# A hybrid decoder trunk on eight cores: the product of zeros goes, the gate sums get 64 rows, the mask's product becomes fp32r

### Which function is being tuned?

```python
u = rmsnorm(h, norm_g); z = u @ w_in
y_rg  = rglru(...)                    # gated linear recurrence
y_fox = forgetting_attention(...)     # softmax attention with a decay
y_ml  = mlstm(...)                    # matrix memory, in chunks of 128
h = h + concat(y_rg, y_fox, y_ml) @ w_out
h = h + sigmoid(rmsnorm(h) @ w_ple_gate) * (p @ w_ple)

# forgetting attention: c = cumsum(log sigmoid(f)) per head
s = q @ k.T * scale + c[q_pos] - c[k_pos]
s = where(k_pos <= q_pos, s, -inf)
y = softmax(s) @ v

# mlstm, the state that the last chunk sees
C = sum over earlier chunks of (w[s] * k[s]) outer v[s]
n = sum over earlier chunks of  w[s] * k[s]
```

### What does the change do?

Four edits, which go together in pairs. The product by zeros is gone, and the first head's first product in the bank has the start flag instead; the second head's first product has none. The gate sums are now products of 64 rows, of `ones_r` by the whole 64 rows of `sums_r`. For that GpSimd clears `sums_r` ahead of its 17th own chunk (`j == 16`), once the recurrence is through; SyncE's row DMAs wait for the clearing (`s_sz`), and no longer for `s_rd`. The identity and the mask get copies in fp32r, made by VectorE behind the copy of the ones, and the mask's product takes these; TensorE's first scores wait for three copies, where they waited for one.

```diff
-        zeros = cst[0:1, :, :].rearrange("p i c -> p (i c)")[:, 1:P + 1]
-        ones_r = at("ones_r", [P, P], FR, o)
+        ones_r, ident_r, mask_r = [at(n, [P, P], FR, o + 512 * i) for i, n in enumerate(("ones_r", "ident_r", "mask_r"))]
+        s_sz = sem("last_rows_cleared")
                 elif kind == "row":
                     sp.wait_ge(s_gd, GD_ROWS)
-                    sp.wait_ge(s_rd, RD * RG_T)
+                    sp.wait_ge(s_sz, 1)
             for j in range(len(OWN_STEPS)):
                 i = j % OWN_RING
+                if j == 16:
+                    g.wait_ge(s_rd, RD * RG_T)
+                    g.memset(sums_r[:, :, :].bitcast(F32), 0.0).then_inc(s_sz, 1)
                 g.wait_ge(l_own[i], 16 * (j // OWN_RING + 1))
             def scores(p):
-                    pe.wait_ge(s_or, 1)
+                    pe.wait_ge(s_or, 3)
...
-                        two = slice(FOX_D * e, FOX_D * e + 2)
-                        mm(S_BANKS[e][:, half(c)], ones_r[two, :], sums_r[two, p, half(c)], start=False, stop=(c == 0))
+                        d = slice(FOX_D * e, FOX_D * (e + 1))
+                        mm(S_BANKS[e][:, half(c)], ones_r[d, :], sums_r[d, p, half(c)], start=False, stop=(c == 0))
                 for e in range(2):
-                    mm(S_BANKS[e][:, OWN0:], ident, mask, start=False, stop=True).then_inc(s_sc, 1)
+                    mm(S_BANKS[e][:, OWN0:], ident_r[:, :], mask_r[:, :], start=False, stop=True).then_inc(s_sc, 1)
             def state(q, b):
-                if b == 0:
-                    mm(pC[:, 0:2 * CV], zeros, vt[unit % 2][0:1, :, :].rearrange("p h e -> p (h e)"), start=True,
-                       stop=False)
                 for i in range(2):
-                    last = mm(pC[:, i * CV:(i + 1) * CV], kw[unit % 2][:, i, :], vt[unit % 2][:, i, :], start=False,
-                              stop=(b == OWN - 1 and i == 1))
+                    last = mm(pC[:, i * CV:(i + 1) * CV], kw[unit % 2][:, i, :], vt[unit % 2][:, i, :],
+                              start=(b == 0 and i == 0), stop=(b == OWN - 1 and i == 1))
                 if b == 0:
                     dve.wait_ge(s_oin, 2)
                     v.tensor_copy(ones_r[:, :], ones).then_inc(s_or, 1)
+                    v.tensor_copy(ident_r[:, :], ident).then_inc(s_or, 1)
+                    v.tensor_copy(mask_r[:, :], mask).then_inc(s_or, 1)
```

### What does the profiler show before the change?

The page is one execution under the profiler, slowest core; times in us unless marked ns, Lnnn a source line. Parts: engine busy times, 40 slices in busy tenths (PEclk is TensorE's granted clock), DMA queues, the critical chain, the costliest instruction groups (busy, mean ns, idle before and its releaser), DMA issues. The chain is left out here.

```text
span 379.0 us, 4832 instructions; the slowest of 8 cores (374.6 to 379.0 us)
## 1 busy us (share of the span) xinstructions
PE 361.7 (95%) x1765; PEld 283.1 (75%) x1765; DVE 209.4 (55%) x382; ACT 194.1 (51%) x344; POOL 91.0 (24%) x91
## 2 busy tenths in 40 slices
PE   0999999999999999999989999999999999999995
PEld 0888887768875777777767888888888857567884
DVE  2744472625698964882535102423314679777876
ACT  3656662443946835745730102411516578676675
POOL 0100185712000046510000000066385000122520
PEclk9999999999999999999999999999999999999998
DMA  6989964301120221200520000932141896264841
GB/s 179 312 278 299 318 221 110 111 29 53 30 57 0 55 86 56 84 1 2 136 85 2 0 2 30 251 88 83 55 133 49 235 293 194 84 195 140 270 147 56
DMA packets 24391, 45.55 MB, mean 120 GB/s; under 512 B 2864, under 2 KB 3760, under 8 KB 24368
## 3 DMA queue, kind: packets, MB, share of 16 engines
q1 hardware_dynamic: 23664, 44.56, 39.3%
q10 hardware_dynamic: 704, 0.69, 0.6%
HBM read 44.64 MB, written 0.52 MB: 119 GB/s over the span
## 5 line engine op out<-in xcount | busy, mean ns | idle before, releaser
L475 POOL CAST own_h<-own_raw 128x512 fp32r<-128x512 f32 x40 | 28.0, 699 | 247.6 <-DMA own_raw<-in_w_own 192.6
L489 PE MATMUL pA<-main_h,xh 128*128 128x512 f32 x188 | 78.4, 417 | 1.9 <-DVE main_l L1310 1.6
L491 PE MATMUL pA<-main_h,xl 128*128 128x512 f32 x188 | 73.7, 392 | 0.0
L490 PE MATMUL pA<-main_l,xh 128*128 128x512 f32 x188 | 73.3, 390 | 0.0
L1310 DVE TENSOR_TENSOR main_l<-main_raw,main_h 128x512 fp32r<-128x512 f32 x82 | 57.9, 741 | 12.8 <-ACT main_h L949 12.3
L477 POOL TENSOR_TENSOR own_l<-own_raw,own_h 128x512 fp32r<-128x512 f32 x40 | 55.9, 1397 | 3.2
L949 ACT ACTIVATE main_h<-main_raw 128x512 fp32r<-128x512 f32 x82 | 47.4, 624 | 14.0 <-DMA main_raw<-in_w_all 13.6
L489 PEld LDWEIGHTS pA<-main_h,xh 128*128 128x128 f32 x188 | 35.3, 188 | 10.9 <-DVE main_l L1310 4.4
L491 PEld LDWEIGHTS pA<-main_h,xl 128*128 128x128 f32 x188 | 35.3, 188 | 7.8
L490 PEld LDWEIGHTS pA<-main_l,xh 128*128 128x128 f32 x188 | 35.4, 188 | 6.6 <-issue 0.7
L489 PE MATMUL pA<-xh,main_h 128*128 128x512 f32 x64 | 27.4, 428 | 0.0
(11 more groups left out here) (358 smaller groups left out, 705.0 us busy)
## 6 DMA issues: line engine op xcount, KB each, us to landing
main_raw<-in_w_all SPq DMA_DIRECT2D x40, 256.0 KB, 6.2
own_raw<-in_w_own SPq DMA_DIRECT2D x36, 256.0 KB, 2.7
main_raw<-in_w_out SPq DMA_DIRECT2D x24, 256.0 KB, 4.6
xraw<-in_xT SPq DMA_DIRECT2D x16, 256.0 KB, 8.2
xn<-in_x SPq DMA_DIRECT2D x8, 512.0 KB, 8.7
main_raw<-in_w_own SPq DMA_DIRECT2D x12, 256.0 KB, 5.0
late_raw<-in_w_gate SPq DMA_DIRECT2D x10, 256.0 KB, 6.7
main_raw<-in_w_gate SPq DMA_DIRECT2D x6, 256.0 KB, 8.6
```

The source lines that it names most:

```text
L475: g.tensor_copy(own_h[i][:, :], own_raw[i][:, :]).then_inc(s_oh, 1)
L489: mm(bank, st_h, mv_h, start=first, stop=False)
L490: mm(bank, st_h, mv_l, start=False, stop=False)
L491: return mm(bank, st_l, mv_h, start=False, stop=last)
```

### What were the times without the change?

| | us |
|---|---|
| median of 3 runs | 380.84 |
| lowest and highest run | 380.39, 381.79 |
| span of the profiled execution, slowest core | 379.0 |
| spans of the eight cores | 374.6 to 379.0 |
| TensorE busy | 361.7 |
| VectorE, ScalarE, GpSimd busy | 209.4, 194.1, 91.0 |

### What happened to the run time?

New time over old: 0.9932, so faster.

The changed kernel takes 377.89 us (median of 6 runs, 377.38 to 379.60), the kernel before 380.64 (6 runs, 380.14 to 381.79). The ratio is 0.9932, with a 95% interval of 0.9918 to 0.9947: 2.75 us less, which is beyond the 0.5% that the prediction took as the least to be told from no change, by a little. The forecast was 377.9.

What follows compares the result with a forecast made beforehand. TensorE's instruction stream was taken as the bound. Zeros 1.66 plus attention 1.26 give 2.92 us, taking the profiled span from 379.0 to 376.1; with the median 1.84 above it, 377.9 us, range 376.9 to 379.5.

Steps and rivals of the forecast that it cites:

- TensorE's stream sets the time between the first edit and the attention: At the two products of zeros: each removal shortens TensorE's stream by 0.83 us, and all 1.66 us reach the end.
- The gate sums save a change of division, 0.20 a job, and run side by side: In each scores job: 64-row gate sums share the keys' division, saving about 0.20 us, with two heads' products at a time.
- The mask: 0.22: In each scores job: the fp32r mask has two instructions fewer, at 0.11 us each, so 0.22 us saved.
- 3 x 0.42 = 1.26: In the attention: each scores job 0.42 us shorter, counted for three of four jobs, 1.26 us.
- Why an fp32r product of 128 columns takes 0.11: Mask product: 0.11 us, taken from fp32 instructions of 130 columns; something other than columns, perhaps weight loads, sets the pace.
- The second job's gain is lost at VectorE: Second scores job: VectorE is still at its split, so TensorE's wait at the probabilities' transposes grows from 0.9 to 1.3 us.
- The clearing has cover: GpSimd's clearing of sums_r: about 4.2 us, ending near 208; first held chunk needed at 246.81, so it costs nothing.
- the rival: Clearing holds GpSimd's own chunks: beyond 41 us of clearing TensorE waits; a clearing of 50 us gives 384 us; chance 0.03.
- Absorbed gains: In the attention VectorE and ScalarE set the pace, so only the zeros count: 379.2 us; chance 0.12.
- a mask without gain: In the scores jobs, fp32r of 128 columns is as slow as fp32: 2.26 us gained, 378.6 us; chance 0.10.
- the mask by columns alone: In the scores jobs, mask products take 0.06 us each, a job 0.53 shorter: 377.6 us; chance 0.07.
- halves in turn: In the gate sums, 64-row pairs no longer run side by side, 0.46 us more per job: 379.3 us; chance 0.04.

Runs made afterwards that it cites:

- the 128-row zeros: The changed kernel with a product of zeros put back, of 128 rows in place of one, from a tile GpSimd clears ahead; one run, 381.07 us.
- the mask alone: The kernel before with only the fp32r mask and its copies, zeros and two-row gate sums as before; ratio 0.9992 (0.9960 to 1.0023).

### Why was the prediction right, point by point?

- *TensorE's stream sets the time between the first edit and the attention.* Right. 1.65 of the 1.66 forecast came out between A and B, and all of it is there at the end: B to S1 moved by 0.03.
- *What a product of one row costs beside its passes.* Right, and shown by itself: 0.43 for its instructions and 0.40 for the two changes of division.
- *The gate sums save a change of division, 0.20 a job, and run side by side.* Right. In the record the first pair doesn't start 0.43 behind the last key product, as I said it would; it starts 0.03 behind and is 0.80 long. The distance to the second pair tells it.
- *The mask: 0.22.* Right for TensorE's stream: a job is shorter by 3.69 - 3.27 = 0.42. This is the term that was mis-sized all the same: where VectorE waits, the first head's product counts, and it ends 0.36 earlier (0.20 and 0.16). So "3 x 0.42 = 1.26" came out as 0.36 + 0.36 + 0.41, and with 0.05 of the second job it is 1.18. I had priced the stream and not the signal. The two mask starts are 0.17 apart, and not 0.11; the 0.11 stands between the second and what follows (306.78 to 306.89).
- *Why an fp32r product of 128 columns takes 0.11.* The size was right and the reason given for it was not; as far as that reason goes, it is luck. The prediction took it from fp32 instructions of 130 columns, which come to 0.11, and concluded that columns no longer count there. But an fp32 instruction takes about twice as long as an fp32r one of as many columns: 0.43 for 512 (a key product is two of them, and they start at 305.17 and 305.60) against 0.23, and 0.215 for 260 (the two of the 128-row zeros, from 154.98 to 155.41) against 0.12 for 256. So 0.11 for 130 fp32 columns goes with the columns, and says nothing of a lower bound for fp32r. What shows that bound is the mask alone, with 0.11 for 128 columns where half of 0.12 would be 0.06. The weight loads start 0.11 apart there, also from 306.83 to 306.94, where the products stand 0.28 apart (306.89 to 307.17). That makes them the likely cause; no run changed a load by itself, so it isn't shown.
- *The second job's gain is lost at VectorE.* Right but for 0.05 of 0.36. The prediction let the maximum start right behind the split; in fact it waited those 0.05 us for the mask. TensorE's wait grew to 1.2, not 1.3, as the job was shorter by 0.36 and not by 0.42 where it counts.
- *Behind the attention.* ScalarE isn't busy to the end, as the prediction has it: ahead of 366.41 us it idles for 1.23 us. The stretch is shorter by 0.41 all the same.
- *The clearing has cover.* Right in effect, and wrong in one number: the first of the held chunks is due at 240.89, not 246.81. The clearing took 3.5, not 4.2; in the changed kernel, from the split of the first held chunk, done at 210.0, to its product at 240.8 are 31 us. The point from which the clearing would cost is six microseconds nearer than the rival said: 35 us of clearing in place of 41.
- *The rivals.* Absorbed gains, a mask without gain, the mask by columns alone and halves in turn each fell, by a stretch of its own. The weight load in the Trainium skill ("TensorE: Matmul & The Clock Gate", "LDWEIGHTS (loading the stationary operand)"), 107 ns for 128 columns, agrees with the 0.11 for a mask product. The 55.6 ns that the prediction quotes is that page's figure for products alone; its section "Back-to-back issue gap" counts no weight load in it and puts a stream of loads and products at about 81 ns for 128 columns. This stream, in fp32r, shows 110, and the measurement decides.

The sum was 2.92, the stretches give 2.80 and the medians 2.75. That the time met the forecast to 0.01 us is luck: the attention's term was too large by 0.08, and the median before moved by 0.2 with three more runs.

### What carries over to other kernels?

Read what a small product costs from the starts of its neighbours: if it uses so many fewer rows than they do that the array is divided in another way, it pays for two changes of division, 0.40 us here, and giving it their shape, over a cleared buffer, can be cheaper than giving it less work. Where another engine waits for a product, price the instruction that signals, not the whole group. And before a gain is counted, look whether the engine that should use it is idle there: here a split of 0.7 us in VectorE's row, and 1.3 us of ScalarE's steps ahead of a copy, held 1.26 us (11.54 to 10.28), more than the 64-row gate sums and the fp32r mask gave together, 1.18.

### What did the runs show of the hardware?

- A change of the array's division between neighbouring products cost about 0.20 us in two places: 0.40 for the two around a product of one row, 0.20 for the one between 64 rows and two. The key products of one head and the other, in rows 0 to 63 and 64 to 127, started 0.01 apart.
- An fp32 instruction took about twice an fp32r one of as many columns, 0.43 against 0.23 for 512. So an fp32r product of 128 columns, one instruction of 0.11 in place of two, saved half and not three quarters.
- A record of TensorE can start ahead of its work: the 64-row gate sums start 0.03 us behind the key product ahead of them and last 0.80, where the second pair lasts 0.40 and starts 0.67 behind that key product, as 0.43 and 0.23 would have it.
- GpSimd's clearing of 4,096 columns took 3.52 us, 0.44 for each 512, less than the 0.53 that the one of 512 took the earlier trace rows.
- In the profiles before and after, eight cores that reach A up to 5.5 us apart agree within 0.07 us in each stretch from S1 to S4, so medians over all cores told changes of 0.05 us that the times could not.
